# Gated delta rule on eight cores: per-head sums of squares from ScalarE's accumulators, in place of one wide square and a VectorE sum

### What is the reference?

```python
def gated_delta_rule(q, k, v, g, beta):   # chunks; the state is carried from chunk to chunk
    ...
    def step(state, xs):
        q_i, k_i, u_i, w_i, gc_i, a_i = xs
        v_new = u_i - jnp.einsum("bhck,bhkv->bhcv", w_i, state)
        o_i = (jnp.einsum("bhck,bhkv->bhcv", q_i * jnp.exp(gc_i)[..., None], state)
               + jnp.einsum("bhcs,bhsv->bhcv", a_i, v_new))
        ...
        state = state * jnp.exp(g_last)[..., None, None] + jnp.einsum(
            "bhck,bhcv->bhkv", k_dec, v_new)
        return state, o_i

def rmsnorm(x, g):
    xf = x.astype(jnp.float32)
    y = xf * lax.rsqrt(jnp.mean(xf * xf, axis=-1, keepdims=True) + EPS)
    return (y * g.astype(jnp.float32)).astype(x.dtype)

# in gdn_mla_mixer
o = gated_delta_rule(q, k, v, g, beta)
o = rmsnorm(o, o_norm) * jax.nn.silu(z.reshape(b_, t_, GDN_HEADS, GDN_DV).astype(f32))
```

### What does the change do?

One ScalarE square of 512 columns becomes four of 128 columns, one for each head, each with an accumulator that writes the head's sum into `ssn`. VectorE's sum and its waits go. GpSimd's scale waits for ScalarE, and the squares of a block wait until GpSimd has read the sums of the block before.

```diff
@@ act_gdn_round
     if there(r):
         act.wait_ge(e.sem, e.at(r, "O"))
         if r:
-            act.wait_ge(v.sem, v.at(r - 1, "ssn"))
-        act.activation(out=k.sqo, in_=b4(k, 7), func=AF.Square).then_inc(a.sem, a.up(r, "sqo"))
+            act.wait_ge(g.sem, g.at(r - 1, "rsn0"))
+        for h in range(4):
+            ins = act.activation(out=k.sqo[:, h, :], in_=b4(k, 7)[:, h, :], func=AF.Square,
+                                 accum_out=k.ssn[:, h:h + 1])
+        ins.then_inc(a.sem, a.up(r, "sqo"))
         act.wait_ge(v.sem, v.at(r, "S"))
         act.copy(out=k.S_b, in_=k.S_f).then_inc(a.sem, a.up(r, "S"))
@@ dve_gdn_round
         ins.then_inc(v.sem, v.up(r, "S"))
-        dve.wait_ge(a.sem, a.at(r, "sqo"))
-        if r:
-            dve.wait_ge(g.sem, g.at(r - 1, "rsn"))
-        dve.tensor_reduce(out=k.ssn, in_=k.sqo, axis=AX.X, op=ALU.add).then_inc(v.sem, v.up(r, "ssn"))
@@ pool_gdn_round
     if there(r):
-        pool.wait_ge(v.sem, v.at(r, "ssn"))
+        pool.wait_ge(a.sem, a.at(r, "sqo"))
```

### What does the profiler show before the change?

One profiled execution on the slowest core, in us unless ns is written; L12 is line 12 of the kernel. 1 busy time (PEld: TensorE's weight loads), 2 busy tenths in 40 slices (PEclk: granted clock), 3 DMA queues, 4 the chain that ended last, 5 costly groups with the idle time before them and its releaser, 6 DMA issues.

```text
span 2694.4 us, 34705 instructions; the slowest of 8 cores (2677.4 to 2694.5 us)
## 1 busy us (share of the span) xinstructions
PE 2145.6 (80%) x11667; PEld 1074.3 (40%) x11852; DVE 1126.3 (42%) x1455; ACT 1101.1 (41%) x1995; POOL 664.3 (25%) x619
## 2 busy tenths in 40 slices
PE   3679366657888668889999996677577889999998
PEld 1234255533333234444444443232234444444443
DVE  4457466645444144641222112588534652222111
ACT  3444377733433344752122112576544663122111
POOL 2234255530000331430030013243350331031002
PEclk9889677768888879999999998788798999999999
DMA  9143133213000730416402402143470405522321
GB/s 200 16 47 32 31 37 37 33 32 128 1 1 1 123 81 9 75 21 113 81 10 47 79 16 36 20 61 45 65 142 8 75 1 102 90 63 60 73 40 63
DMA packets 91891, 147.92 MB, mean 55 GB/s; under 512 B 31981, under 2 KB 56557, under 8 KB 86087
## 3 DMA queue, kind: packets, MB, share of 16 engines
q0 software_dynamic: 74320, 99.64, 23.7%
q1 hardware_dynamic: 17399, 46.05, 6.6%
HBM read 235.81 MB, written 8.45 MB: 91 GB/s over the span
## 4 chain that ended last, share of the span: by engine, by line
PE 66%; DVE 10%; ACT 8%; issue 8%; DMA 3%; POOL 2%; POOLq 1%; SPq 0%; DVEq 0%; ACTq 0%
PE ps L296 60%; PE ps L958 1%; PE ps L1700 1%; PE ps L1699 1%; ACT PT L2051 1%; DVE tops L1782 1%; DMA gR_x<-gates 1%; DVE xc_g L925 1%; DVE xc L2693 1%; DMA xs_f<-x 1%; DMA e_wout<-e_w_out 1%; POOLq L306 1%; DVE A L2677 1%; DVE xc L2724 1%; ACT Qb_y L1256 1%
## 5 line engine op out<-in xcount | busy, mean ns | idle before, releaser
L296 PE MATMUL ps<-hT,wgu 128*128 128x512 bf16 x2760 | 605.5, 379 | 9.1 <-ACT hT L2326 5.2
L296 PEld LDWEIGHTS ps<-hT,wgu 128*128 128x128 bf16 x2816 | 275.3, 98 | 338.7 <-issue 7.4
L2376 DVE TENSOR_TENSOR actT<-tmp,ps 128x512 bf16<-128x512 f32 x176 | 121.1, 688 | 482.9 <-PE ps L296 474.4
L428 POOL TENSOR_TENSOR x<-x,tmp 128x1024 f32<-128x1024 f32 x96 | 236.5, 2465 | 348.8 <-DVE tmp L421 348.8
L296 PE MATMUL ps<-wout,actT 128*128 128x512 bf16 x1378 | 305.2, 379 | 5.6 <-DVE actT L2376 4.0
L2343 ACT ACTIVATE tmp<-ps 128x512 f32<-128x512 f32 x176 | 105.1, 597 | 469.8 <-PE ps L296 469.8
L421 DVE SCALAR_TENSOR_TENSOR tmp<-ps,rs,gain 128x1024 f32<-128x1024 f32 x64 | 82.2, 1284 | 356.4 <-ACT rs L412 351.0
L407 ACT ACTIVATE junk<-ps 128x1024 bf16<-128x1024 f32 x64 | 65.5, 1024 | 352.8 <-PE ps L296 352.8
L296 PEld LDWEIGHTS ps<-wout,actT 128*128 128x128 bf16 x1408 | 136.9, 98 | 167.7 <-issue 5.8
L2204 POOL DMA_DIRECT2D wgu<-ffn_w_in x44 | 25.3, 576 | 508.3 <-PE ps L296 508.3
L296 PE MATMUL ps<-VW,PT 128*128 128x512 bf16 x498 | 114.9, 379 | 34.5 <-ACT PT L2051 29.7
(11 more groups left out here) (327 smaller groups left out, 3709.6 us busy)
## 6 DMA issues: line engine op xcount, KB each, us to landing
wgu<-ffn_w_in POOLq DMA_DIRECT2D x44, 1024.0 KB, 9.3
xs_f<-x SPq DMA_DIRECT2D x16, 512.0 KB, 14.7
gR_x<-gates SPq DMA_DIRECT2D x32, 256.0 KB, 7.0
x<-x SPq DMA_DIRECT2D x4, 2048.0 KB, 19.0
y<-x SPq DMA_DIRECT2D x16, 512.0 KB, 2.6
gain<-norm_gains SPq DMA_DIRECT2D x12, 512.0 KB, 5.0
wsl_g<-e_w_in POOLq DMA_DIRECT2D x24, 256.0 KB, 4.3
wout<-ffn_w_out POOLq DMA_DIRECT2D x2, 2816.0 KB, 28.9
```

Source lines behind the costliest of these rows:

```text
L296: ins = pe.matmul(out, a, b, start=(i == 0), stop=(i == len(pairs) - 1))
L428: pool.tensor_tensor(out=k.x[:, t, :], in0=k.x[:, t, :], in1=tmp[i % 2], op=ALU.add).then_inc(S("pool_x").sem, S("pool_x").up(st, t))
L2376: dve.tensor_tensor(out=k.actT[:, fc, tb * 512:(tb + 1) * 512], in0=k.sgate[n % 2], in1=bank(k, (n % 2) * 2 + 1), op=ALU.mult).then_inc(ac ...
```

### How fast was the old version?

| what | value |
|---|---|
| median of runs | 2690.34 us |
| the profiled execution's own time | 2695.88 us |
| its span (slowest core, core 1) | 2694.5 us |
| spans of the cores | 2677.4 to 2694.5 us |
| mean granted clock of that core | 0.901 |
| PE / DVE / ACT / POOL busy over the span | 80% / 42% / 41% / 25% |
| squares of the rule (16) start from, to | 344.5 us, 564.2 us |
| window 362 to 575 us: busy PE, DVE, ACT, POOL | 133.14, 137.07, 152.26, 105.35 us |
| the same window, granted clock | 0.76 |
| window 451.5 to 462.5 us: busy PE, DVE, ACT, POOL | 7.56, 6.28, 9.87, 4.18 us |
| window 362 to 531 us: ACT's waits, all for PE | P copies 36.8 us (22 times), new values 3.4 us (6 times) |
| window 362 to 575 us: PE waits for ACT's Q copy | 29.5 us (39 times) |
| window 362 to 575 us: the scale on POOL waits for the DVE sum | 24.9 us (11 times) |

### What did the forecast say?

It took ScalarE's unbroken second half of each chunked-rule round as the bound: +0.91 us a round, 14.6 us at most over 16, twelve paying in full, +11 us, so 2701 us, range 2692 to 2710, within 2% at 0.97.

### Did it help?

The edit hardly moved the run time (+0.43%).

The changed kernel takes 2702.89 us (median) against 2691.04 us: ratio 1.0043, 95% interval 1.0025 to 1.006. It is slower, by 11.85 us at the medians, and within 2%. The ratios, and the mean times given with the experiments, are of the executions in which no die ran at a lower clock than the other.

The account below looks back on a forecast made before the run.

Parts of the forecast that it names:

- Direction and mechanism: Second half of each chunked-rule round: ScalarE never idles there, so the squares' time moves everything behind, up to next round's products.
- ScalarE's price per piece: ScalarE's squares in the rule: about 0.35 us a piece, 1.40 us for four against 0.49 us, +0.91 us a round.
- VectorE's removed sum: VectorE in the rule: 0.69 us sum and 1.09 us wait go, counted as nothing because VectorE idles shortly after.
- The strongest objection: VectorE, 1.78 us ahead, gives Y1 and T early; next round's first half regains ScalarE's loss: about 2687 us; no separate chance.
- The sum: Whole kernel: at most 16 x 0.91 = 14.6 us in the rule, taken as +11 us, giving 2701 us.
- Twelve rounds at 0.91 us: Chunked rule: 12 of its 16 rounds pay ScalarE's added time in full, +11 us.
- GpSimd: the scale: GpSimd in the rule: four squares end at 1.40 us plus release, so the scale comes nearly as before, at 1.69 us.
- four or five rounds: Rule rounds where GpSimd's masks, late from transfer, hold up scale and output, giving ScalarE some slack.

### Why was the prediction right, and which terms of its sum were off?

**The main cause.** Of the 11.85 us, the part that the runs explain, about half, lies in the rule (16 blocks): that stretch is longer because four squares with accumulators hold ScalarE 1.01 us a round where one square of 512 columns held it 0.49 us, and they stand in the half of the round in which ScalarE goes from operation to operation without a pause. Moving these same squares a few operations ahead, into the time in which ScalarE waits for a product of TensorE, shortened the rule from 223.7 to 211.6 us and made the kernel faster than the one before (ratio 0.998, interval 0.9967 to 0.9992). That is 12.1 of the 15.2 us that the squares hold in fifteen rounds. The comparison with the kernel before changes form and place together: the 0.49 us of the wide square left the busy half too, and no run moved the wide square alone, so nothing here says that accumulators as such gain. With VectorE's part held as it was, ScalarE's new form alone costs 7.0 us of the rule (218.4 to 225.4 us) with the sum in, 7.7 us (216.0 to 223.7 us) with it out. Fifteen rounds lie between the first and the last square, and 0.52 us times 15 is 7.8 us, so nearly all of it reached the end of the rule. The wait that carries it shows the same: over the twelve middle rounds (mean of eight cores) TensorE waited for ScalarE's copy ahead of the product that joins the inverse's halves 13.5 us before and 20.0 us after, 0.54 us more a round; 13.6 us with only VectorE's sum left out, 20.0 us with it put back, and 7.3 us with the squares moved.

**Direction and mechanism: right.** The prediction read from the timeline that ScalarE has no idle time through the second half of a round and that whatever lengthens there moves everything behind. The rounds bear it out kind by kind. In the kernel before, rounds in which a product of VectorE is slowed beside GpSimd's mask additions (over 0.7 us for 0.42 us) took 15.50 us (30 of 96 middle rounds) and the others 14.95 us (66); after, 16.08 us (28) and 15.30 us (68). The last two rounds went from 19.91 to 20.95 us together. The plainest rounds are those with TensorE's clock granted in full and no such overlap: 14.13 us before (9 rounds) and 14.74 us after (3). With VectorE's sum left out of the kernel before they took 14.06 us (12), with it put back into the changed one 14.70 us (3), and with the squares moved 13.57 us (7). There the form costs about 0.6 us, the place gives 1.17 us back, and VectorE's sum is worth under 0.1 us.

**ScalarE's price per piece: too high.** The prediction took 0.35 us a piece, from exponentials with accumulators in cross-attention (0.46 us for 256 columns) less 0.106 us for the shorter row, and so +0.91 us a round. Measured: 0.25 us a piece and +0.52 us a round. The exponentials it used as a model also read a bias from SBUF, one value for each partition (`bias=k.nmx`); the squares have none. The model was 0.1 us a piece too high, and the bias is the likely reason. The Trainium skill, "ScalarE: Activation LUTs", section "What ACT_TABLE_LOAD costs", states that each pointer operand of 128 x 1 adds about 93 ns; the difference here agrees, 0.1 us, though no run changed the bias alone. The kernel before held a nearer row: its 512-column square without a bias, after which the next operation started at 0.49 us. Less three times 0.106 us for the narrower piece, plus the 0.09 us by which the reading of an accumulator delays the next exponential, that gives an estimate of 0.26 us a piece.

**VectorE's removed sum: taken as nothing, worth at most about 2 us.** The prediction gave no gain to the removed 0.69 us and its wait of 1.09 us, because VectorE is idle shortly after. Leaving the sum out of the kernel before shortened the rule by 2.4 us; putting it back into the changed kernel lengthened it by 1.7 us. Each is about as large as its uncertainty of 2 us, and in the whole time the kernel without the sum was no faster (ratio 1.0007, interval 0.9996 to 1.0019). The step itself is borne out: with the sum put back, sum and wait took 25.9 us of VectorE's time over the twelve middle rounds, and in the changed kernel VectorE waited 24.7 us longer for TensorE's products instead (62.1 us for 37.4 us, means of eight cores). The strongest objection, that VectorE's freedom would regain all, had the right sign and a fifth to a third of the size needed.

**The sum: near by luck, through errors that offset each other.** Twelve rounds at 0.91 us gave +11 us, with the change acting only in the rule. In the profiles, the rule is 5.3 us longer: 7 to 7.7 us from ScalarE less about 2 us from VectorE's side. The rest of the measured 11.85 us is not in the rule, and this the prediction did not foresee. By the times at which fixed operations occur (means of eight cores), the last output copy of the rule came at 566.8 us before and 571.0 us after, the first post-norm square of the residual at 906.2 and 911.4 us, the last one at 2676.7 and 2684.5 us: 4.2, then 5.2, then 7.8 us. The last step, 2.6 us over some 1770 us of the span, stands in a part of the code that did not change. The same part was 2.3 us longer than before with the squares moved, 2.3 us with VectorE's sum left out, and 2.5 us with it put back.

That this is only the spread between executions is unlikely. The mean of the eight cores' spans, over all the executions compared, was 2683.5 us for the kernel before (14 executions), 2693.5 us for the changed one (4, in another session), 2679.3 us with the squares moved (6), 2685.7 us with VectorE's sum left out (8) and 2696.0 us with it put back (5). Against the kernel before that is +10.0, -4.2, +2.2 and +12.6 us, where the rule changed by +5.3, -6.8, -2.4 and +7.0 us. All four variants are so 2.6 to 5.6 us longer outside the rule. What they share that would cause it, no run tells; this stays open. What is shown is the rule's share, about half of the difference of the medians.

**GpSimd: the scale.** The prediction said that GpSimd could start the scale (the inverse root that it makes from the sums) at nearly the same time after the first square as before (1.69 us there). Where it waited for the squares this holds, and more: in a round of core 7 after, it started 1.37 us behind the first square (392.26 to 393.63 us). Where its masks had been late it came to the scale only after its own work, 2.59 us behind the first square in a round of core 0 (357.29 to 359.88 us). The prediction expected four or five rounds in which masks late from their transfer would hide ScalarE's price, and so let only twelve pay. In the slowest core GpSimd waited for that transfer 26.0 us in ten waits after and 8.0 us in five before (362 to 531 us); but other cores went the other way (23.4 us before on core 4, 13.5 us after), and the mean of eight cores hardly moved (12.4 us before, 13.9 us after, twelve middle rounds). With ScalarE's form alone worth 7.0 to 7.7 of the 7.8 us that fifteen rounds could pay, this slack hid about 1 us or less by these means; free of the overlap, rounds became 0.35 us longer, and with it 0.58 us. No run shows four rounds going free, so this step is not borne out; it made the forecast smaller where the price per piece made it larger.

### What carries over to other kernels?

Price an operation by the distance to the next start in a row of the same form: with or without a bias read from memory, with or without an accumulator, at the same width. Then ask in which half of the round it stands: the same eight operations cost 12.1 us less in the wait a few operations ahead than behind a queue without gaps, with only ScalarE's order changed. Here a sum taken from an engine that idled shortly after, and given to one that ran without a pause, lost time, even though ScalarE took on 0.52 us a round and VectorE was rid of 0.69 us of work.

### What did the runs show of the hardware that was not expected?

Reading ScalarE's accumulator is an operation of its own in the trace. It is shown as 0.19 to 0.24 us long, but the next piece starts 0.09 us behind its start: four pieces take 4 x (0.16 + 0.09) = 1.0 us. By these starts, 0.36 of the 0.52 us added are the reads and the rest is the splitting; no run has the pieces without the reads.

A product on VectorE with both inputs in SBUF took 0.9 to 1.5 us in place of 0.42 us where GpSimd's mask additions ran beside it. First all sixteen of this product in core 1 of the kernel before (shortest, median and longest in ns), then one in core 0 of the kernel with the squares moved, with GpSimd's addition beside it:

```profile
L1342 DVE TENSOR_TENSOR Pb_y<-Lo_x,same_x x16: 415/755/1408, 313.9 to 541.8; 128x512 bf16<-128x512 bf16 x16
```

```profile
445.61 1.26 POOL L1423 TENSOR_TENSOR gain<-gR_x,maskS_x 128x512 f32<-128x512 f32 x1 [0.18 <-DMA gR_x<-gates]
445.67 1.48 DVE L1347 TENSOR_TENSOR Pb_y<-Lo_x,same_x 128x512 bf16<-128x512 bf16 x1
```

Started just behind GpSimd's addition, the product takes 1.48 us in place of 0.42 us and ends 0.28 us behind that addition. Such rounds are 0.55 to 0.8 us longer in every kernel (15.50 for 14.95 us before, 16.08 for 15.30 us after, 14.92 for 14.30 us with the squares moved). The Trainium skill, "SBUF — State Buffer", section "Who interferes with whom", says that a VectorE instruction with two SBUF inputs contends with a GpSimd instruction that reads SBUF; these rows agree. In the rounds where it occurs, 28 to 30 of 96 before and after, the overlap goes with about as much time as the change costs a round; no run took it away.

TensorE's granted clock from 345 to 550 us, mean of eight cores, was 0.79 before, 0.78 after, 0.80 without VectorE's sum and 0.83 with the squares moved. It was highest with the squares moved, where the rounds are shortest. A higher clock may be part of that gain, but the gain does not need it: among rounds with the clock granted in full, the moved squares still took 13.57 us for 14.74 us.
